# Delta rule's scan: forward direction woven into the merges, token-major outputs, output norm by chunk

**Trace summary.** The page is one execution under the profiler, slowest core; times in us unless marked ns, Lnnn a source line. Parts: engine busy times, 40 slices in busy tenths (PEclk is TensorE's granted clock), DMA queues, the critical chain, the costliest instruction groups (busy, mean ns, idle before and its releaser), DMA issues.

```text
span 3419.3 us, 53900 instructions
## 1 busy us (share of the span) xinstructions
PE 3370.2 (99%) x21149; PEld 2850.1 (83%) x21149; DVE 1851.2 (54%) x3170; ACT 1446.2 (42%) x2618; POOL 1950.5 (57%) x1236
## 2 busy tenths in 40 slices
PE   8999999999999999999999999999999999999999
PEld 6777778999877768898987787789897888779898
DVE  6465747747546574783832364357374124357463
ACT  4335535545233563562611243346162135236251
POOL 6433356868544333686865444447676565536675
PEclk9999999999999999999999999999999999999999
DMA  3221123322223102333232211122333223213232
GB/s 137 83 84 35 39 81 106 104 99 98 88 81 116 45 16 85 105 105 104 97 103 86 92 62 62 62 81 93 105 99 114 81 93 104 80 58 111 94 106 93
DMA packets 85017, 298.02 MB, mean 87 GB/s; under 512 B 9464, under 2 KB 11640, under 8 KB 84400
## 3 DMA queue, kind: packets, MB, share of 16 engines
q1 hardware_dynamic: 83296, 291.16, 25.5%
q0 software_dynamic: 1296, 3.15, 0.3%
q10 hardware_dynamic: 192, 0.47, 0.1%
HBM read 285.88 MB, written 8.86 MB: 86 GB/s over the span
## 4 chain that ended last, share of the span: by engine, by line
PE 90%; DVE 6%; ACT 2%; issue 1%; DMA 0%; POOL 0%; SPq 0%; DVEq 0%; ACTq 0%; POOLq 0%
PE PSUM L421 15%; PE PSUM L420 15%; PE PSUM L419 15%; PE PSUM L2175 7%; PE PSUM L2177 7%; PE PSUM L2176 7%; PE PSUM L1153 2%; PE PSUM L1154 2%; PE PSUM L1155 2%; DVE SLABS L1834 1%; DVE OUTER_PRODUCT L1831 1%; PE PSUM L1193 1%; PE PSUM L1177 1%; PE PSUM L1165 1%; PE PSUM L2766 1%
## 5 line engine op out<-in xcount | busy, mean ns | idle before, releaser
L323 POOL TENSOR_SCALAR W_HIS<-SLABS 128x1024 fp32r<-128x1024 f32 (+3 forms) x286 | 318.0, 1112 | 743.6 <-DMA SLABS<-w_k 721.6
L325 POOL TENSOR_TENSOR W_LOS<-SLABS,W_HIS 128x1024 fp32r<-128x1024 f32 (+3 forms) x286 | 720.4, 2519 | 23.9
L420 PE MATMUL PSUM<-H_LO,W_HIS 128*128 128x512 f32 x1168 | 461.3, 395 | 0.0
L2176 PE MATMUL PSUM<-H_LO,W_HIS 128*128 128x256 f32 x1600 | 449.0, 281 | 0.0
L421 PE MATMUL PSUM<-ACT_HI,W_LOS 128*128 128x512 f32 x928 | 368.6, 397 | 0.0
L419 PE MATMUL PSUM<-ACT_HI,W_HIS 128*128 128x512 f32 x928 | 367.2, 396 | 0.5 <-DVE ACT_LO L570 0.5
L419 PE MATMUL PSUM<-H_HI,W_HIS 128*128 128x512 f32 x912 | 367.0, 402 | 0.6 <-issue 0.6
L421 PE MATMUL PSUM<-H_HI,W_LOS 128*128 128x512 f32 x912 | 361.9, 397 | 0.0
L420 PE MATMUL PSUM<-ACT_LO,W_HIS 128*128 128x512 f32 x896 | 353.9, 395 | 0.0
L615 DVE TENSOR_TENSOR PSUM<-PSUM,FACTORS 128x512 f32<-128x512 f32 x150 | 103.9, 696 | 393.3 <-PE PSUM L421 358.4
L2176 PEld LDWEIGHTS PSUM<-H_LO,W_HIS 128*128 128x128 f32 x1600 | 301.8, 189 | 0.4
(11 more groups left out here) (620 smaller groups left out, 8451.0 us busy)
## 6 DMA issues: line engine op xcount, KB each, us to landing
SLABS<-w_k SPq DMA_DIRECT2D x406, 512.0 KB, 3.3
SLABS<-w_k SPq DMA_DIRECT2D x32, 768.0 KB, 4.3
SLABS<-w_k SPq DMA_DIRECT2D x32, 640.0 KB, 4.0
X<-w_k SPq DMA_DIRECT2D x2, 2048.0 KB, 8.7
SLABS<-w_k SPq DMA_DIRECT2D x16, 256.0 KB, 2.9
ARENA<-gate_rows SPq DMA_DIRECT2D x8, 512.0 KB, 5.9
X<-xT SPq DMA_DIRECT2D x4, 512.0 KB, 6.6
gate_rows<-RT SPq DMA_DIRECT2D x8, 256.0 KB, 2.0
```

The costliest lines, as they stand in the source:

```text
L323: nc.gpsimd.tensor_scalar(hi, raw, 1.0, 0.0, MUL, ADD).then_inc(pool_step, 1)
L325: nc.gpsimd.tensor_tensor(lo, raw, hi.bitcast(F), SUB).then_inc(slab_split[s], 1)
L420: mm(out, w_hi, rhs[1](k), start=False, stop=False)
L2176: mm(out, tl(hi, k), rhs[1](k), start=False, stop=False, skip_group_check=True)
```

**Timings so far.**

| what | value |
|---|---|
| time, median of 3 runs (lowest to highest) | 3423.02 us (3422.93 to 3426.19) |
| span of the profiled execution | 3419.3 us |
| busy: TensorE (PE), VectorE (DVE), ScalarE (ACT), GpSimd (POOL) | 3370.2, 1851.2, 1446.2, 1950.5 us |
| chain that ended last, by engine | PE 90%, DVE 6%, ACT 2%, issue 1% |

**Task.**

```python
def gated_delta_chunked(q, k, v, beta, g):            # one direction
    ...
    a_kk = jnp.where(strict, jnp.einsum("bhnid,bhnjd->bhnij", k_beta, k) * decay, 0.0)
    t_inv = lax.linalg.triangular_solve(eye + a_kk, ...)          # (I + A)^-1 per chunk
    u = jnp.einsum("bhnij,bhnjd->bhnid", t_inv, v * beta[..., None])
    w = jnp.einsum("bhnij,bhnjd->bhnid", t_inv, k_beta * jnp.exp(gcum)[..., None])
    qk = jnp.einsum("bhnid,bhnjd->bhnij", q, k) * decay
    def step(state, inp):                                          # serial over the chunks
        qd, kd, ui, wi, qki, gt = inp
        v_new = ui - jnp.einsum("bhcd,bhde->bhce", wi, state)
        o = jnp.einsum("bhcd,bhde->bhce", qd, state) + jnp.einsum("bhcj,bhje->bhce", qki, v_new)
        state = state * gt[..., None, None] + jnp.einsum("bhcd,bhce->bhde", kd, v_new)
        return state, o
    ...
def bidir_gated_deltanet(q, k, v, beta, g):
    return fwd + bwd                                               # bwd on flipped inputs
...
        y_dn = (rmsnorm per head of o * silu(z)) @ w_o_dn[l]
```

**Modification.**

- The forward direction is scanned by itself, all four pairs in two halves; its steps are put between the pieces of the merges (`merge` and `merge_copies` are generators that the engines' streams step through). The backward direction is scanned after the merges, four chains (one per pair), so four dependent steps stand there in place of eight.
- The forward states and new values of each chunk are kept (`HISTORY`, `VALUES`); the forward output products are issued during the backward steps. Outputs are token-major: weights are the query matrices and the values are the moving operand.
- The norm runs by chunk: ScalarE squares, VectorE sums by rows, root and reciprocal on columns, a product on VectorE, then four transposes on TensorE and one operation for gain and gate. GpSimd's gate product and the norm by `norms_pe`, `norms_act` and `norms_dve` are gone.
- The turn in a merge transposes 64 rows instead of 128. Filling products beside the merges are fewer. All four diagonal copies of the backward merge are VectorE's.
- GpSimd makes the key factors of pairs 0 and 1 before the backward substitution, the rest and the query factors after it. The first slabs of the output product and what is queued behind them wait for the forward outputs (`oc` 4) instead of for the merges.

```diff
@@ ScalarE (delta_act) @@
...
+            def first_values(step, g):
+                act.wait_ge(*first_scan("vn", step, g))
+                for i, p in enumerate((2 * g, 2 * g + 1)):
+                    for hh in range(2):
+                        c0 = p * P + hh * 64
+                        last = nc.scalar.activation(VALUES[step][:, c0:c0 + 64], BANK[4 + g][:, 256 + i * P + hh * 64:256 + i * P + hh * 64 + 64],
+                                                    ACT.Copy, scale=col(BETA, p, 0, step, hh))
+                last.then_inc(dn["vz"], 1)
+
...
+            steps = merge_copies(0, 2)
+            next(steps)
+            next(steps)
+            first_values(0, 0)
+            next(steps)
+            next(steps)
+            first_states(0)
+            next(steps)
+            first_values(0, 1)
+            nc.scalar.activation(STAT[:, 56:57], eps_col(1.0), ACT.Sqrt)
+            steps = merge_copies(1, 0)
+            next(steps)
+            next(steps)
+            next(steps)
+            first_states(1)
+            next(steps)
+            first_values(1, 0)
+            next(steps)
+            first_values(1, 1)
+            steps = merge_copies(1, 2)
+            next(steps)
+            next(steps)
+            first_values(2, 0)
+            next(steps)
+            first_values(2, 1)
+            next(steps)
+            next(steps)
+            first_values(3, 0)
+            first_values(3, 1)
+
...
+            def out_squares(i):
+                act.wait_ge(*nth("o", i + 1))
+                if i >= 2:
+                    act.wait_ge(*nth("sums", i - 1))
+                nc.scalar.activation(OUT_SQ[i % 2], BANK[OUT_BANK[NCH - 1 - i]][:], ACT.Square).then_inc(dn["sq"], 1)
+
+            def out_roots(i):
+                act.wait_ge(*nth("sums", i + 1))
+                sums = SUMS[:, 8 * (NCH - 1 - i):8 * (NCH - i)]
+                nc.scalar.activation(sums, sums, ACT.Sqrt, scale=1.0 / DN_D, bias=eps_col(64 * EPS)).then_inc(dn["root"], 1)
+
+            def out_high(i):
+                n = NCH - 1 - i
+                act.wait_ge(normed, need(normed))
+                nc.scalar.activation(tiles(H_LO2[:, 4 * SEQ:8 * SEQ], PAIRS)[:, :, n * P:(n + 1) * P], of_chunk(6, n), ACT.Copy).then_inc(h_hi, 1)
+
+            second_values(0)
+            second_values(1)
+            out_squares(0)
+            second_values(2)
+            out_roots(0)
+            out_squares(1)
+            second_values(3)
+            out_roots(1)
+            out_squares(2)
+            out_squares(3)
+            out_roots(2)
+            out_roots(3)
+            for i in range(NCH):
+                out_high(i)
@@ TensorE (delta_pe) @@
-                            last = nc.tensor.transpose(tl(pair2(b + 1), k), tl(mat(q, d), k), C("ident"))
+                        last = nc.tensor.transpose(tiles(BANK[b + 1], 8)[:, k, :], tl(mat(q, d), k)[h0:h0 + 64, :], C("ident")[h0:h0 + 64, h0:h0 + 64])
...
+            def first_keys(step, g):
+                pe.wait_ge(*first_scan("s", step - 1, g))
+                for i, p in enumerate((2 * g, 2 * g + 1)):
+                    last = mm(tl(BANK[4 + g], i), tl(A(10 + p), step), tl(HISTORY[step], p), start=True, stop=True)
+                last.then_inc(dn["ks"], 1)
+
+            def first_inverse(step, g):
+                if step:
+                    pe.wait_ge(*first_scan("r", step, g))
+                elif g:
+                    pe.wait_ge(*nth("oz", 1))
+                else:
+                    pe.wait_ge(*nth("kept4", 1))
+                for i, p in enumerate((2 * g, 2 * g + 1)):
+                    if step == 0:
+                        pe.wait_ge(*nth("t64", p + 1))
+                    rhs = tl(REST, p) if step else tl(A(14 + p), 0)
+                    for hh in range(2):
+                        last = mm(BANK[4 + g][:, 256 + i * P + hh * 64:256 + i * P + hh * 64 + 64], tl(mat(p, 0), hh * NCH + step),
+                                  rhs[:, hh * 64:hh * 64 + 64], start=True, stop=True)
+                last.then_inc(dn["vn"], 1)
+
+            def first_update(step, g):
+                pe.wait_ge(*first_scan("vz", step, g))
+                for i, p in enumerate((2 * g, 2 * g + 1)):
+                    if step == 0:
+                        pe.wait_ge(*nth("kd", p + 1))
+                    last = mm(tl(BANK[4 + g], i), tl(kdec(p, 0), step), tl(VALUES[step], p), start=True, stop=True)
+                last.then_inc(dn["su"], 1)
+
+            def open_bank(bank):
+                mm(BANK[bank][:], KR[:, 3 * P:4 * P], KR[:], start=True, stop=False, skip_group_check=True)
+
...
+            steps = merge(0, 2)
+            next(steps)
+            next(steps)
+            first_inverse(0, 0)
+            fill_pe(BANK[7], 4)
+            next(steps)
+            next(steps)
+            first_update(0, 0)
+            next(steps)
+            queries(0)
+            first_inverse(0, 1)
+            first_keys(1, 0)
+            fill_pe(BANK[0], 8)
+            pe.wait_ge(*nth("inv", INVERSE_ROWS[1]))
+            steps = merge(1, 0)
+            next(steps)
+            next(steps)
+            next(steps)
+            first_update(0, 1)
+            queries(1)
+            next(steps)
+            first_inverse(1, 0)
+            first_keys(1, 1)
+            next(steps)
+            first_update(1, 0)
+            first_inverse(1, 1)
+            steps = merge(1, 2)
+            next(steps)
+            first_update(1, 1)
+            first_keys(2, 0)
+            next(steps)
+            queries(2)
+            first_keys(2, 1)
+            first_inverse(2, 0)
+            next(steps)
+            first_update(2, 0)
+            first_inverse(2, 1)
+            next(steps)
+            queries(3)
+            first_update(2, 1)
+            first_keys(3, 0)
+            next(steps)
+            first_keys(3, 1)
+            first_inverse(3, 0)
+            first_inverse(3, 1)
             pe.wait_ge(*nth("t64", 8))
-            for p in range(PAIRS):
-                mm(BANK[p][:], KR[:, 3 * P:4 * P], KR[:], start=True, stop=False, skip_group_check=True)
             pe.wait_ge(*nth("qk", 2 * PAIRS))
-            pe.wait_ge(*nth("zero", 1))
-            for g in range(2):
-                pe.wait_ge(*nth("kd", 2 * g + 2))
-                pe.wait_ge(*nth("qd", 4 * g + 4))
-                chains = [(c, 2 * g + c // 2, c % 2) for c in range(4)]
-                for step in range(NCH):
-                    order = [(c, p, d, step if d == 0 else NCH - 1 - step) for c, p, d in chains]
+            for n in range(NCH):
+                open_bank(OUT_BANK[n])
+
...
+            pe.wait_ge(*nth("kd", PAIRS))
+            pe.wait_ge(*nth("qd", 2 * PAIRS))
+            for step in range(NCH):
+                n = NCH - 1 - step
+                out = BANK[OUT_BANK[n]]
+
+                def second_out(p):
+                    for hh in range(2):
+                        c0 = p * P + hh * 64
+                        last = mm(BANK[OUT_BANK[n + 1]][:, c0:c0 + 64], tl(qkd(p, 1), hh * NCH + n + 1), VALUES_1[:, c0:c0 + 64],
+                                  start=False, stop=True, skip_group_check=True)
+                    return last
+
+                if step:
+                    for p in range(PAIRS):
+                        pe.wait_ge(*second_scan("s", step - 1, p))
+                        mm(BANK[CHAIN_BANK[p]][:, 0:P], tl(A(10 + p), n), tl(STATE_1, p), start=True, stop=True).then_inc(dn["ks"], 1)
+                for p in range(PAIRS):
                     if step:
+                        last = second_out(p)
+                        if p == PAIRS - 1:
+                            last.then_inc(dn["o"], 1)
+                        pe.wait_ge(*second_scan("r", step, p))
+                    elif p == 2:
+                        pe.wait_ge(*first_scan("vz", 3, 1))
+                    rhs = tl(REST_1, p) if step else tl(A(14 + p), n)
+                    for hh in range(2):
+                        last = mm(BANK[CHAIN_BANK[p]][:, P + hh * 64:P + hh * 64 + 64], tl(mat(p, 1), hh * NCH + n), rhs[:, hh * 64:hh * 64 + 64],
+                                  start=True, stop=True)
+                    last.then_inc(dn["vn"], 1)
+                if step == 0:
+                    first_out(3)
+                else:
+                    first_out(3 - step)
+                for p in range(PAIRS):
+                    if step:
+                        mm(tl(out, p), tl(qdec(p, 1), n), tl(STATE_1, p), start=False, stop=False, skip_group_check=True)
+                    if step < NCH - 1:
+                        pe.wait_ge(*second_scan("vz", step, p))
+                        mm(BANK[CHAIN_BANK[p]][:, 2 * P:3 * P], tl(kdec(p, 1), n), tl(VALUES_1, p), start=True, stop=True).then_inc(dn["su"], 1)
+                if step == 3:
+                    turn_out(0)
+                    for p in range(PAIRS):
```

(194 more changed lines are left out.)

307 lines of the change are left out of this document (159 added, 148 removed).

**Effect.** Slower: a run takes 1.6% more time than it did.

The kernel became slower: the median of four executions is 3483.38 us (3457.78 to 3491.05) against 3423.63 us before (also four, 3422.93 to 3426.19), a ratio of 1.0159 with a 95% interval of 1.0122 to 1.0197. The four executions differ more than those of before, and their mean granted TensorE clock differs with them: 3457.78 us at 0.984, 3476.78 us at 0.979, 3489.97 us at 0.973 and 3491.05 us at 0.975. The kernel before has 0.995 to 0.997.

What follows compares the result with a forecast made beforehand. It took the scan as bound by TensorE's own stream more than by hand-overs between engines. Per layer, merge +8, scan -15, norm -6 gave -13 us; taking 12, 24 in all, it predicted 3399 us, range 3385 to 3413.

Steps and rivals of the forecast that it cites:

- About 4 us of the forward chain fits beside the backward substitution: Backward substitution, each layer: of some 15 us moved off the scan, about 4 fit there; 11 us lengthen the backward merge.
- slower case: Woven in-order streams stall in the merge, 15 us, and late slabs add 4 us per layer: 3437 us; chance of slower 0.09.
- The backward merge goes from 25 to about 33 us: Backward merge, each layer: moved products add 11 us, fewer fills and transposes save an estimated 4, ScalarE copies add: +8 us.
- The scan falls from 44 to 29 us: the products are only moved: Backward scan, each layer: two groups' work less some 15 us of forward inverse, update and key products moved elsewhere.
- The norm's 14 us become about 8: Norm behind the scan, each layer: three of four chunks finish under the last steps, only the last one's chain stays: -6 us.

**Why the prediction was wrong.**

It forecast 3399 us, 24 us faster; the kernel took 3483 us, 60 us longer. The main cause is TensorE's clock. In the profiled execution of the changed kernel (3457.78 us) the clock was at its lower level, 1.2 in place of 2.4 GHz, for about 110 us, against 27 us before: 71 us of it in the first layer's merges and scan, 34 us in the second layer's forward merge. In the other three executions it was 146 to 188 us. This time is called half clock below; it is reckoned from an execution's mean clock.

- **What half clock costs.** Over the four executions of the changed kernel, time goes as 3411 us + 0.44 us per microsecond of half clock, to within 4 us. The trace has the same price: 32 products of 64x64 take 3.67 us at half clock and 2.08 us at full, so 0.43 us is lost per microsecond. In the profiled execution the two layers had 60 and 19 us more half clock than before; at 0.44 that is 26.5 and 8.5 us, and the layers were 25.9 and 10.1 us longer. With only the writing of its start zeros moved from ScalarE to GpSimd, the kernel took 3452 us, and its five executions (62 to 160 us of half clock) go as 3408 us + 0.44 us. Adding 108 filling products, whose results nobody uses (some 25 us of work), cut the half clock to 48 to 69 us and made the changed kernel 25 us faster by the medians, 3458 us; the changed kernel's line plus 25 us gives 3457 us for 48 us of half clock, and 3454.62 and 3456.78 us were measured. At the 27 us of the kernel before the two lines give 3423 and 3420 us: the time before. This is an extrapolation, since the lowest points are at 111 and 62 us. By it the lower clock accounts for the whole slow-down, and at equal clock the change would have gained next to nothing.
- **"About 4 us of the forward chain fits beside the backward substitution."** This is the step that failed. It took TensorE's durations at full clock for work that would run at half. The forward merge, with the chain's first pieces, ran at a mean of 0.61, and TensorE came to the backward merge 13.6 and 15.2 us late in the two layers, although the substitution ended on time. At full clock the step would nearly have held: where filling products kept the clock at 1.00 there, the backward merge came 7.7 us late, with 8.4 us of fills ahead of it; as these also covered a wait of 2.19 us, some 1.5 us of lateness would be left without them (an estimate). Nothing in the prediction's sum, nor its slower case (stalls and late slabs), had this term. The hint was there: the clock was 0.93 in the backward merge before, and filling products stood in the old merges.
- **"The backward merge goes from 25 to about 33 us."** At full clock it was nearly right: 31.0 us in the second layer. In the first, at 0.68, the same products took 42.8 us.
- **"The scan falls from 44 to 29 us: the products are only moved."** At full clock it took about 39 us, 10 us more in each layer. So this term was mis-sized, and it is most of the 24 us that should have been gained at equal clock. The output products were not only moved; turned token-major, each loads 128 weight columns (192 ns) where it loaded 64 (136 ns) for the same result, and costs 0.11 us against 0.06 us: 5.7 us for the 128 of a layer. That form alone, put into the old kernel, cost 20 us (3443.8 us), some 13 us of it at equal half clock. It is about half of the missing 24 us; the rest was not broken down.
- **"The norm's 14 us become about 8."** About 10 us, from the last output product to the first of the branch's output product: the term was nearly right.
- **The slower case, engines stalling on one another,** was put at 15 us more in each layer's merge. It is out as the main cause: TensorE's waits in the stage grew by 2.5 us in the first layer and 4.8 us in the second, 7.3 us of the 36.0 us that the two stages grew, where the clock comes to 35 us. (By these figures the rest became some 6 us shorter.) A wait can still be what a fall of the clock begins with; that was not excluded.

What stays open is which part lets the clock fall. A 2.19 us wait behind ScalarE's zeros came just ahead of the first fall in the first layer; but in the second layer the first fall came before that wait, and with the zeros moved away the clock fell as well. Put alone into the old kernel, fewer fills gave 41 us of half clock, 64-row turns 27 to 69 us and token-major outputs 34 to 62 us, each more than its 27 us in most executions and none near 111. The weaving itself was not tried without the other parts, and no experiment held the clock at full level through the whole stage.

**What to carry to other kernels.**

When TensorE's own products set the end, look at the granted clock of the stretch before costing a move: here a merge that showed 0.93 before showed 0.68 after, and its products took up to 1.8 times as long (3.67 against 2.08 us) while the page went on showing the engine busy. Filling products that look like waste can be what keeps a stage fast; take them out, and put them in, by measurement: 108 of them made one kernel 25 us faster, and as many in other places, in a kernel that differed by its zeros, brought nothing. Which operand is the weights is a cost of its own: with equal results, measure the form that loads fewer weight columns and streams more; here it cost 0.06 us a product against 0.11 us.

**What the runs showed of the hardware.**

- The clock stayed at 0.50 for 30.7 us (366 to 396 us) with TensorE shown busy almost all the time, on products of 32 and 64 rows among fewer full ones; it rose behind eight 128x512 fills that began at 392.84 us, and fell again in the small products after them. That the small products are the reason is not shown.
- The same stretch of the scan, busy for 3.53 and 3.62 of 5 us, was followed by a fall of the clock in one layer and not in the other.
- One program's executions spread by 33 us (3457.78 to 3491.05 us) with the length of the half-clock stretches, while ten executions of the old kernel without its fills all had a mean of 0.994.
